# A 31-tap causal convolution on GpSimd: each tap as one two-input product of both channel halves, its weights read with a step of zero

**Trace summary.** How to read it: one execution, slowest core, us unless ns; L and a number is a source line. 1 busy time by engine, 2 the same in 40 slices (tenths; PEclk the granted TensorE clock), 3 DMA queues, 4 the chain that set the end, 5 groups by cost and what they waited for, 6 DMA issues and landing times.

```text
span 1680.2 us, 25136 instructions
## 1 busy us (share of the span) xinstructions
PE 1517.0 (90%) x10333; PEld 1380.9 (82%) x10333; DVE 926.6 (55%) x1084; ACT 640.6 (38%) x704; POOL 231.3 (14%) x237
## 2 busy tenths in 40 slices
PE   6999989779889998899989878979999897799995
PEld 5999989459689997899979757859999895589994
DVE  4554454954655453645455574465555545566765
ACT  4333342323443332533343322354333333444442
POOL 2000000993000000000000399000000005000000
PEclk9999989769999999899989967999999996899997
DMA  9655274100175544655455500055553650456430
GB/s 313 213 180 170 94 237 123 15 1 1 62 234 184 189 134 152 201 177 193 135 173 158 108 1 1 1 161 192 187 188 104 214 184 25 151 194 207 156 119 25
DMA packets 174421, 233.35 MB, mean 139 GB/s; under 512 B 4620, under 2 KB 156004, under 8 KB 174222
## 3 DMA queue, kind: packets, MB, share of 16 engines
q1 hardware_dynamic: 169648, 223.75, 40.6%
q10 hardware_dynamic: 4094, 8.49, 2.5%
q0 software_dynamic: 608, 0.12, 0.0%
HBM read 228.15 MB, written 4.19 MB: 138 GB/s over the span
## 4 chain that ended last, share of the span: by engine, by line
PE 83%; DVE 11%; ACT 3%; DMA 2%; issue 1%; DVEq 0%; POOLq 0%; SPq 0%; ACTq 0%
PE bank L415 69%; PE bank L964 4%; PE bank L625 1%; DMA w_gate<-in_ffn_w_gate_dram 1%; DVE gate_lo L400 1%; DVE up_lo L400 1%; PE bank L747 1%; DVE work L1157 1%; DMA w_down<-in_w_in_dram 1%; PE bank L922 1%; PE bank L962 1%; PE bank L759 1%; DVE spare L787 1%; DVE work L1219 0%; DVE work L1155 0%
## 5 line engine op out<-in xcount | busy, mean ns | idle before, releaser
L415 PE MATMUL bank<-hT_hi,up_hi 128*128 128x256 f32 x1072 | 305.3, 285 | 1.6 <-DVE hT_lo L643 1.6
L415 PE MATMUL bank<-hT_lo,up_hi 128*128 128x256 f32 x1072 | 304.8, 284 | 0.0
L415 PE MATMUL bank<-hT_hi,up_lo 128*128 128x256 f32 x1072 | 304.6, 284 | 0.0
L415 PE MATMUL bank<-hT_hi,gate_hi 128*128 128x256 f32 x1040 | 296.9, 285 | 4.3 <-DVE hT_lo L643 4.3
L415 PE MATMUL bank<-hT_lo,gate_hi 128*128 128x256 f32 x1040 | 296.1, 285 | 0.0
L415 PE MATMUL bank<-hT_hi,gate_lo 128*128 128x256 f32 x1040 | 295.9, 284 | 0.0
L400 DVE TENSOR_TENSOR up_lo<-w_up,up_hi 128x2048 fp32r<-128x2048 f32 x70 | 160.5, 2293 | 178.6 <-ACT up_hi L395 178.5
L400 DVE TENSOR_TENSOR gate_lo<-w_gate,gate_hi 128x2048 fp32r<-128x2048 f32 x69 | 158.1, 2291 | 158.0 <-ACT gate_hi L395 157.9
L395 ACT ACTIVATE up_hi<-w_up 128x2048 fp32r<-128x2048 f32 x70 | 134.3, 1918 | 241.2 <-PE bank L415 229.2
L415 PEld LDWEIGHTS bank<-hT_hi,up_hi 128*128 128x128 f32 x1072 | 207.5, 194 | 2.0 <-DVE up_lo L400 2.0
L415 PEld LDWEIGHTS bank<-hT_lo,up_hi 128*128 128x128 f32 x1072 | 207.4, 193 | 0.0
(11 more groups left out here) (308 smaller groups left out, 2192.0 us busy)
## 6 DMA issues: line engine op xcount, KB each, us to landing
w_gate<-in_ffn_w_gate_dram SPq DMA_DIRECT2D x44, 1024.0 KB, 5.5
w_up<-in_ffn_w_up_dram SPq DMA_DIRECT2D x44, 1024.0 KB, 5.3
w_down<-in_ffn_w_down_dram SPq DMA_DIRECT2D x44, 1024.0 KB, 4.9
w_up<-in_w_in_dram SPq DMA_DIRECT2D x12, 1024.0 KB, 5.9
w_down<-in_w_in_dram SPq DMA_DIRECT2D x12, 1024.0 KB, 7.0
w_gate<-in_w_up_dram SPq DMA_DIRECT2D x11, 1024.0 KB, 6.0
w_up<-in_w_up_dram SPq DMA_DIRECT2D x11, 1024.0 KB, 5.1
w_down<-in_w_down_dram SPq DMA_DIRECT2D x11, 1024.0 KB, 5.0
```

Source lines behind the costliest of these rows:

```text
L415: mm = pe.matmul(out_, lhs(l_), rhs(r_), start=first and i == 0, stop=last and i == 2, **kw)
```

**Old kernel.**

| | before |
|---|---|
| median of 3 runs | 1687.08 us (1685.65 to 1688.52) |
| profiled execution, its own time | 1682.44 us |
| its span | 1680.2 us |
| granted TensorE clock, mean | 0.931 |
| TensorE busy (PE) | 1517.0 us, 90% |
| VectorE busy (DVE) | 926.6 us, 55% |
| ScalarE busy (ACT) | 640.6 us, 38% |
| GpSimd busy (POOL) | 231.3 us, 14% |
| chain that ended last | PE 83%, DVE 11%, ACT 3%, DMA 2% |

**Reference program.**

```python
def _conv_mixer(u, dw_w, dw_b, ln_w, ln_b):
    f32 = jnp.float32
    z = u[..., :D_CONV] * jax.nn.sigmoid(u[..., D_CONV:])
    z = lax.conv_general_dilated(z, dw_w.astype(f32)[:, None, :], window_strides=(1,),
                                 padding=[(CONV_WIDTH - 1, 0)],
                                 dimension_numbers=('NWC', 'WIO', 'NWC'),
                                 feature_group_count=D_CONV) + dw_b.astype(f32)
    mu = jnp.mean(z, axis=-1, keepdims=True)
    var = jnp.mean(jnp.square(z - mu), axis=-1, keepdims=True)
    z = (z - mu) * lax.rsqrt(var + CONV_LN_EPS) * ln_w.astype(f32) + ln_b.astype(f32)
    return jax.nn.silu(z)
```

**Patch.** The first tap was one `tensor_scalar` (product and bias) for each half; it becomes a `tensor_tensor` product of both halves and a `tensor_tensor` sum with the bias. Each of the other 30 taps had one `tensor_scalar` product for each half and one `tensor_tensor` sum of both; it now has one `tensor_tensor` product of both halves and the same sum. The second operand of the product is the two weight columns of the tap, each repeated along the tokens by an access pattern whose step is zero. Each instruction still waits for the one before it.

```diff
-            for c in range(2):
-                ins = pool.tensor_scalar(mix[:, 6 + c, :], z[:, c, :], col("conv_dw_w", 2 * (CONV_W - 1) + c),
-                                         col("conv_dw_b", c), mult, add)
-            link(ins)
-            part = proj[:, CG:CG + 2, 1:]
+            part, acc = proj[:, CG:CG + 2, 1:], mix[:, 6:8, :]
+
+            def per_channel(name, i, n):
+                at = ROWS[name] + 2 * i
+                return par[:, at:at + 2].unsqueeze(2).broadcast_to([P, 2, n])
+
+            link(pool.tensor_tensor(part, z, per_channel("conv_dw_w", CONV_W - 1, SEQ), mult))
+            link(pool.tensor_tensor(acc, part, per_channel("conv_dw_b", 0, SEQ), add))
             for lag in range(1, CONV_W):
-                for c in range(2):
-                    ins = pool.tensor_scalar(part[:, c, lag:], z[:, c, 0:SEQ - lag],
-                                             col("conv_dw_w", 2 * (CONV_W - 1 - lag) + c), None, mult)
-                link(ins)
-                ins = pool.tensor_tensor(mix[:, 6:8, lag:], mix[:, 6:8, lag:], part[:, :, lag:], add)
+                n = SEQ - lag
+                link(pool.tensor_tensor(part[:, :, lag:], z[:, :, 0:n], per_channel("conv_dw_w", CONV_W - 1 - lag, n),
+                                        mult))
+                ins = pool.tensor_tensor(acc[:, :, lag:], acc[:, :, lag:], part[:, :, lag:], add)
                 if lag < CONV_W - 1:
                     link(ins)
             ins.then_inc(S["conv_acc"], 1)
```

**Effect.** The kernel now needs 1.8% more time.

| | before | after |
|---|---|---|
| median | 1687.8 us (1685.65 to 1689.34, 4 runs) | 1718.28 us (1714.71 to 1721.69, 4 runs) |
| ratio to before | | 1.0185, 95% interval 1.0159 to 1.021 |
| span of the profiled execution | 1680.2 us | 1712.4 us |
| GpSimd busy | 231.3 us, 237 instructions | 186.2 us, 177 instructions |
| VectorE busy | 926.6 us | 961.4 us, as many instructions (1084) |

The account below looks back on a forecast made before the run. It took TensorE to bound the kernel nearly everywhere, with VectorE and short TensorE products in the mixers. Convolution 0 plus 8 us of VectorE waits gave 1695 us, range 1687 to 1706, chance of slower 0.72.

Parts of the forecast that it names:

- The convolution isn't on the chain, so shortening it is worth nothing by itself: Mixers: GpSimd's convolution has 25 us of slack before TensorE; ending some 19 us earlier per layer is worth 0.
- The prediction's count: Convolution, each layer: 60 halves' products removed, 31 two-input ones added, at 1.07 us instead of 1.69.
- VectorE waits for GpSimd's two-input instructions: Mixers: a VectorE product starting beside a two-input GpSimd instruction waits for it, about 0.96 us at worst.
- Four to five more waits in each layer: Mixers, on the chain: two layers times 4.2 more waits times 0.96 us, 8 us.
- And not for the one-input ones: Mixers: VectorE's product ran its normal 0.95 us beside GpSimd's one-input products, which themselves stretched to 3.44 us.
- The step of zero: Experiments' rival, tap products: zero-step reads hold VectorE; a dense operand would return the program to 1686 to 1692 us.
- strongest way otherwise: Mixers: zero-step product doesn't hold VectorE, or GpSimd waits instead; 1687 us, within 0.2%; chance of the same 0.22.

**Why the prediction was wrong: right in the mechanism, four times too small in its size.**

**The cause.** A GpSimd instruction that reads two tensors holds up most VectorE instructions that start beside it on data in SBUF (the two reciprocals kept their 1.73 and 1.74 us), and the change put 33 GpSimd instructions, all with two inputs, beside the stretch in which VectorE sets the pace of the mixer (VectorE's work on the recurrent part, ahead of the attention); before there were 22, of which 7 had two inputs. With the convolution held back until that stretch is over, the stretch takes 22.92 us in layer 1; with the change it takes 46.19, before it took 29.50. The 16.7 us between the last two come in each of the two layers (29.50 to 46.21 us in layer 2). Their 33.4 us account for the loss of 32.2 us in the span. With the same products made one-input (`tensor_scalar`), and nothing else of GpSimd's order changed, the stretch took 32.86 us and the program 1692.89 us instead of 1718.28.

**"The convolution isn't on the chain, so shortening it is worth nothing by itself": held.** It ended at 371.87 us instead of 395.73, and TensorE took its result right behind its own products on line 985, as before. The product of both halves was shorter than forecast, 0.94 us at the end against the 1.07 counted. The prediction's count left out the first tap, where two one-input products go too and a two-input bias sum is added (62 out and 32 in for a layer, not 60 and 31); at a worth of 0 this changes nothing in its sum.

**"VectorE waits for GpSimd's two-input instructions": held.** The prediction read this from two like products (lines 1188 and 1189), 1.91 and 0.95 us, the longer of which started beside a GpSimd sum. Undisturbed, with the convolution held back, both take 0.95 us; after the change they take 1.88 and 1.75. The Trainium skill, page "SBUF — State Buffer", section "Who interferes with whom", says that VectorE with two inputs in SBUF and a GpSimd instruction that reads SBUF exclude each other, and that whichever starts first holds the shared ports for the whole instruction. The trace agrees: VectorE's product ends 0.81 us after GpSimd's sum has ended, at 329.91 against 329.10. By the same section of the Trainium skill VectorE instructions with at most one SBUF input, outside a two-port mode, don't wait; line 1198, with an operand from PSUM, took 2.42 us before and after.

**"Four to five more waits in each layer": this term failed.** The prediction put 4.2 more waits of 0.96 us on the chain of each layer, 8 us in all. The size of one wait was right (0.98 us at most on the products of line 1155, 1.93 against 0.95). The number 4.2 rested on no row; the prediction said only that two-input instructions double and follow closely. Both engines had work back to back, so they took turns, and nearly every VectorE instruction of the stretch was held up. In the stretch VectorE has 31 instructions in the groups that were lengthened, from its second instruction on line 1155 to line 1192, the two reciprocals and the two products with PSUM (line 1182) left out, and GpSimd ran 33. The waits of the stretch come to 46.19 less 22.92, 23.3 us, or 0.75 us for each of the 31. Before they came to 29.50 less 22.92, 6.6 us. The difference of 16.7 us is some 17 waits of 0.96 us for a layer, not 4.2: 33 us for the program instead of 8.

**"And not for the one-input ones": nearly, but not quite.** With the sums of the kernel before replaced by one-input copies, the stretch took 26.95 us, of which 3.1 us over the free time goes with the 19 one-input GpSimd instructions: 0.17 us each, a quarter of what a two-input one costs (23.3 us by 33, 0.71 us). The Trainium skill's rule would hold VectorE for these as it does for the others; the measurement decides, and they cost little. Why they yield isn't settled, and in every run the two-input instruction was a `tensor_tensor` and the one-input one a `tensor_scalar`, so the number of inputs isn't told apart from the kind of instruction. With one-input products over both halves 9.9 us of waits were left (32.86 less 22.92), where the kernel before had 6.6. The kernel with one-input products ran nine two-input instructions in the stretch (the sums among them), the kernel before seven. Two more waits of 0.96 us would make 1.9 of the 3.3 us; this is an estimate, and the rest stays open.

**The rivals.** The step of zero has no part in it: with a dense second operand the kernel took 1718.97 us. The "strongest way otherwise", in which VectorE would make GpSimd wait and lose nothing, got half of it right: GpSimd's instructions did stretch, to 1.59 and 1.72 us, but VectorE lost as well.

**What to carry to other kernels.**

Before two one-input instructions on GpSimd are merged into one with two tensor inputs, look at what VectorE does at the same time: if it runs instruction after instruction on SBUF operands and is on the chain, count up to one wait for each of its instructions there (here 31 of them, 0.75 us each on average), not a few more than were seen so far. GpSimd's slack can be spent the other way: holding the convolution back until VectorE's stretch was over gave 1677.32 us, 0.54% less than the kernel before, with the same merged products: the convolution's last sum then ended at 389.64 us in layer 1, still ahead of TensorE, which took it at 419.23. An engine's busy time says little here: GpSimd's fell from 231.3 to 186.2 us while the program lost 30 us.

**What the runs showed of the hardware that was not expected.**

GpSimd's form of instruction matters more to VectorE than its length: two-input instructions of 1.00 to 1.75 us cost VectorE 0.71 us each (33 of them in its stretch), one-input ones of 0.9 us and more about 0.17. VectorE's `tensor_scalar` instructions waited like its two-input ones: the three on line 1161 took 0.88 us without GpSimd and 3.46 beside its two-input instructions. With the convolution held back beside the attention, where many of VectorE's instructions read PSUM, VectorE's stretch and the attention of layer 1 together took 78.59 us, against 97.26 with the change and 80.97 before. What the same GpSimd work costs beside the attention isn't separated from the granted clock there (0.63 against 0.67).
